# Sample state updates from 32 rows on two banks, rows moved by 0/1 products, and another order of waits

### What does this kernel compute?

```python
# mLSTM, per sample: kc*g are 4 weighted keys of 128, vc 4 values of 256
C_new = C * decay[..., None, None] + jnp.einsum('bshd,bshv->bhdv', kc * g, vc)
# retention, per sample
S_new = S * chunk_decay[:, None, None] + jnp.einsum('bshd,bshv->bhdv', kc * into, vc)
```

### What was edited?

The two blocks of rows, keys and values, become one tile kvst. For each head, two products with a 0/1 matrix (pickA, pickR, built once by ScalarE) spread the 96 rows of kvst, so that the 12 rows of each sample come to stand on one block of 32 partitions, four samples in each of two halves; ScalarE copies both from PSUM into kvR. A sample's update is then a product over the 32 rows of its block. Updates are issued so that neighbours stand on different blocks and write different banks, after all their banks are free. kgm and its GpSimd pass are gone. Further: some tiles at the start of two phases get banks 6, 7 and 3 instead of the ring of three; the values' high parts are written earlier in the retention heads; VectorE does some convolution taps behind the state updates, and some splits, evictions and a state update at other places; GpSimd's back of a head comes one head later.

```diff
 RINGS = {"mix": (4, 5, 6, 7), "five": (3, 4, 5, 6, 7)}
+SPARE = {START["even"] + 3: 6, START["even"] + 4: 7, START["odd"] + 3: 3}
...
         phase = TILES[t][0]
-        use(t, (t - START[phase]) % (3 if phase in ("even", "odd") else 4))
+        use(t, SPARE.get(t, (t - START[phase]) % (3 if phase in ("even", "odd") else 4)))
...
         job(f"ao0{h}", "act", "five")
+        spread_jobs(job, "a", h)
         tile(T0 + BODY + 4 * h + 1)
...
         job(f"aos{h}", "dve", "five")
-        for b in range(4):
+        for b in PAIRED[0]:
             job(f"ass{h}.{b}", "dve", "five")
         tile(T0 + BODY + 4 * h + 3)
-        for b in range(4, NB):
+        for b in PAIRED[1]:
             job(f"ass{h}.{b}", "dve", "five")
...
             late_states(job, h - 1, "five")
+        spread_jobs(job, "r", h)
         tile(group_tile(h, 1))
...
 EARLY_STATES, LATE_STATES = (1, 3), (5, 7)
+PAIRED = ((0, 2, 1, 3), (4, 6, 5, 7))
 VALUE = [START["even"] + n for n, (kind, _) in enumerate(EVEN) if kind == "v"]
...
     return START["odd"] + LEAD + 4 * h + step
+
+
+def spread_jobs(job, kind, h):
+
+    for s in range(2):
+        job(f"{kind}sl{h}.{s}", "act", "five")
...
         kg = att.take("kg", [P, 2, 2, P])
-        kgm = att.take("kgm", [P, NB, P], F32R)
+        kvR = att.take("kvR", [P, 2, P + AV + 2], F32R)
+        att.at += 4 * (P * NB - 2 * (P + AV + 2)) - 16
         at_num = att.at
...
         kgs = att.take("kgs", [P, P])
-        kst = att.take("kst", [P, P], F32R)
-        vst = att.take("vst", [P, AV + 2], F32R)
+        kvst = att.take("kvst", [P, P + AV + 2], F32R)
+        kst, vst = kvst[:, 0:P], kvst[:, P:P + AV + 2]
         stats = att.take("stats", [P, 3, 6])
...
         foldR = even.take("foldR", [P, NS], F32R)
+        pickA = even.take("pickA", [P, 2, P], F32R)
+        pickR = nc.alloc_sbuf_tensor_at("pickR", [P, 2, P], F32R, offset=at_cst + 4 * CONSTS["drop"][0])
+        PICKS = {"a": pickA, "r": pickR}
         drop = nc.alloc_sbuf_tensor_at("drop", [P, BLK], F32R, offset=at_cst + 4 * CONSTS["drop"][0])
...
-        resets_in, kgm_ready, cm_ready = sem("resets_in"), sem("kgm_ready"), sem("cm_ready")
+        resets_in, pick_ready, cm_ready = sem("resets_in"), sem("pick_ready"), sem("cm_ready")
         x_in = [sem(f"x_in{i}") for i in range(PIECES_X)]
...
                 mm(out[:, 0:w], Sp[:, h % 2, 0:P], values_a(h, 0), start=True, stop=True).then_inc(mix_done, 1)
+                spread_rows("a", h, h)
+
+            def spread_rows(kind, h, hg):
+
+                if h == 0:
+                    pe.wait_ge(pick_ready, 1 if kind == "a" else 2)
+                pe.wait_ge(klo_ready, hg + 1)
+                pe.wait_ge(vst_ready, hg + 1)
+                w = P + (AV + 2 if kind == "a" else CV)
+                for s in range(2):
+                    out = free_bank(f"{kind}sl{h}.{s}")
+                    mm(out[:, 0:w], PICKS[kind][STACK, s, :], kvst[STACK, 0:w], start=True, stop=True).then_inc(mix_done, 1)
...
             def updates_a(h, bs):
-                pe.wait_ge(kgm_ready, h + 1)
-                pe.wait_ge(vst_ready, h + 1)
-                for b in bs:
-                    out = free_bank(f"ass{h}.{b}")
-                    mm(out[:, 0:AV + 2], kgm[STACK, b, :], vst[STACK, 0:AV + 2], start=True, stop=True).then_inc(mix_done, 1)
+                wait_empty(pe, f"asl{h}.1")
+                outs = [free_bank(f"ass{h}.{b}") for b in bs]
+                for b, out in zip(bs, outs):
+                    row = QUAD[b // 2]
+                    mm(out[:, 0:AV + 2], kvR[row, b % 2, 0:P], kvR[row, b % 2, P:P + AV + 2], start=True, stop=True).then_inc(mix_done, 1)
...
                 sample_out_a(h)
-                updates_a(h, range(4))
+                updates_a(h, PAIRED[0])
                 tiles([t + 3], operand_of(0))
-                updates_a(h, range(4, NB))
+                updates_a(h, PAIRED[1])
...
             def updates(h, ends):
-                hg = AH + h
-                pe.wait_ge(kgm_ready, hg + 1)
-                pe.wait_ge(vst_ready, hg + 1)
-                for b in ends:
-                    out = free_bank(f"rss{h}.{b}")
-                    for i in range(2):
-                        last = mm(out[:, i * CV:(i + 1) * CV], kgm[STACK, b - 1 + i, :], vst[STACK, 0:CV],
-                                  start=True, stop=True)
-                    last.then_inc(mix_done, 1)
+                wait_empty(pe, f"rsl{h}.1")
+                outs = [free_bank(f"rss{h}.{b}") for b in ends]
+                for i in range(2):
+                    for b, out in zip(ends, outs):
+                        row = QUAD[b // 2]
+                        last = mm(out[:, i * CV:(i + 1) * CV], kvR[row, i, 0:P], kvR[row, i, P:P + CV], start=True, stop=True)
+                        if i:
+                            last.then_inc(mix_done, 1)
...
                     updates(h - 1, LATE_STATES)
+                spread_rows("r", h, AH + h)
                 group(h, 1)
...
                     s.do(act(kg[:, hg % 2, g, :], b[:, g * P:(g + 1) * P], ACT.Copy, scale=wk(g, P)))
-                if hg:
-                    eng.wait_ge(kgm_ready, hg)
+                if h:
+                    wait_job(eng, f"{kind}sl{h - 1}.1")
                 for dst in (kst[ROW[0]], kst[ROW[2]], kgs[0:NS]):
                     s.do(act(dst, b[0:NS, TP:TP + P], ACT.Copy, scale=wk(2, NS)), mix_act if dst.dtype == F32 else kst_hi)
+
+            def picks(to):
+
+                s.do(act(to[STACK], cst[STACK, 0:2 * P].rearrange("p (s c) -> p s c", s=2), ACT.Copy, scale=0.0))
+                s.settle()
+                for x in range(2):
+                    s.do(act(to[STACK, x, :].rearrange("p (i u) -> p i u", u=NS)[:, :, 0:3 * TS].rearrange("p i (j t) -> p i j t", t=TS),
+                             ident[STACK, 0:3 * NS].rearrange("p (j i s t) -> p s i j t", j=3, i=4, s=2)[:, x], ACT.Copy),
+                         pick_ready if x else None)
+
+            def spread_out(kind, h):
+
+                w = P + (AV + 2 if kind == "a" else CV)
+                for x in range(2):
+                    wait_job(eng, f"{kind}sl{h}.{x}")
+                    s.do(act(kvR[:, x, 0:w], mb(f"{kind}sl{h}.{x}")[:, 0:w], ACT.Copy), mix_act)
...
             s.do(act(identR[:], ident, ACT.Copy), drop_ready)
+            picks(pickA)
             def finish(t):
...
                 if h:
-                    wait_job(eng, f"ass{h - 1}.{NB - 1}")
+                    wait_job(eng, f"asl{h - 1}.1")
                 for row in ROW[0:2]:
...
                 product(f"ao0{h}", num[:, h % 2, 0, 0:AV + 1])
+                spread_out("a", h)
                 step_a(t + 2)
...
                 split(last_chunk(t) + 3)
+            picks(pickR)
             eng.wait_ge(rope_ready, 2 * CH)
...
                     weights("r", h + 1, hg + 1)
+                wait_empty(eng, f"rv{2 * h + 1}")
+                if h:
+                    wait_job(eng, f"ros{h - 1}")
+                for row in ROW[0:2]:
+                    s.do(act(vst[row, 0:CV], rvA[0:NS, h, 2, :], ACT.Copy), vst_hi)
                 step(h, 1)
...
                 product(f"ro0{h}", num[:, hg % 2, 0, 0:CV])
+                spread_out("r", h)
                 if h > 1:
...
                 product(f"rsp{h}", pout[:, hg % 2, 0:CV])
-                if h:
-                    wait_job(eng, f"rss{h - 1}.{NB - 1}")
-                for row in ROW[0:2]:
-                    s.do(act(vst[row, 0:CV], rvA[0:NS, h, 2, :], ACT.Copy), vst_hi)
                 samples_high(h, hg)
...
                 t = T0 + BODY + 4 * h
-                step_a(t, urgent=(lambda: updates_a(h - 1, range(4, NB))) if h else None)
+                def last_updates():
+                    updates_a(h - 1, PAIRED[1])
+                    taps_of(t - 3)
+
+                step_a(t, urgent=last_updates if h else None)
                 if h == 0:
...
                     sample_out_a(h)
-                    updates_a(h, range(4))
+                    updates_a(h, PAIRED[0])
                 step_a(t + 3, taps=False, urgent=samples)
-                if h + 1 < AH:
-                    taps_of(t + 1)
-            step_a(T0 + FILL, urgent=lambda: updates_a(AH - 1, range(4, NB)))
+
+            evacuate(T0 + FILL - 1)
+            updates_a(AH - 1, PAIRED[1])
+            taps_of(T0 + FILL - 2)
             taps_of(T0 + FILL - 3)
...
             back("a", AH - 2)
+            split(place(T0 + FILL, 0)[0] + 3)
             masked_scores(0)
...
             normalise("a", AH - 1, AH - 1)
-            split(place(T0 + FILL + 1, 0)[0] + 3)
...
             back("a", AH - 1)
+            split(place(T0 + FILL + 1, 0)[0] + 3)
...
             def last_states(i, behind_split):
-                for b_ in {(1, True): (3, 4), (2, False): (5, 6), (3, False): (7,)}.get((i, behind_split), ()):
```

(13 more changed lines are left out.)

### Where does the old version spend its time?

One profiled execution on the slowest core, in us unless ns is written; L12 is line 12 of the kernel. 1 busy time (PEld: TensorE's weight loads), 2 busy tenths in 40 slices (PEclk: granted clock), 3 DMA queues, 4 the chain that ended last, 5 costly groups with the idle time before them and its releaser, 6 DMA issues.

```text
span 981.2 us, 19121 instructions
## 1 busy us (share of the span) xinstructions
PE 965.9 (98%) x7184; PEld 925.0 (94%) x7184; DVE 747.2 (76%) x1356; ACT 572.5 (58%) x983; POOL 363.3 (37%) x587
## 2 busy tenths in 40 slices
PE   8999999999999999999999999999999999999997
PEld 7998888777999999999999999999999999999996
DVE  6876799989959998874468757777676799898542
ACT  7537767885547566564443466667555666565431
POOL 3103233200046777750026512322322577777101
PEclk9999999999999999999999999999999999999998
DMA  8563564456574454455447547666645454444541
GB/s 302 178 252 129 160 197 153 156 199 198 185 252 153 170 173 166 159 179 179 165 138 246 204 135 237 204 205 218 222 147 204 150 172 165 159 171 151 194 145 49
DMA packets 65115, 177.20 MB, mean 181 GB/s; under 512 B 6064, under 2 KB 24240, under 8 KB 65024
## 3 DMA queue, kind: packets, MB, share of 16 engines
q1 hardware_dynamic: 64736, 174.86, 53.4%
q0 software_dynamic: 288, 1.12, 0.3%
HBM read 154.92 MB, written 21.05 MB: 179 GB/s over the span
## 4 chain that ended last, share of the span: by engine, by line
PE 72%; DVE 3%; ACT 1%; issue 0%; DVEq 0%; ACTq 0%
PE bank L820 22%; PE bank L822 22%; PE bank L821 22%; PE bank L891 1%; PE bank L1180 1%; PE bank L1213 1%; DVE wl L1722 1%; PE bank L1186 1%; PE bank L898 0%; PE bank L1191 0%; PE bank L903 0%; PE bank L1196 0%; PE bank L1195 0%; PE bank L1192 0%; DVE sts L2110 0%
## 5 line engine op out<-in xcount | busy, mean ns | idle before, releaser
L1285 ACT ACTIVATE wh<-raw 128x1024 fp32r<-128x1024 f32 x257 | 271.2, 1057 | 288.9 <-PE bank L822 275.4
L1722 DVE TENSOR_TENSOR wl<-raw,wh 128x1024 fp32r<-128x1024 f32 x257 | 317.6, 1237 | 131.4 <-ACT wh L1285 130.2
L820 PE MATMUL bank<-hH,wh 128*128 128x288 f32 x1144 | 344.4, 301 | 1.9 <-DVE qT L1758 1.7
L821 PE MATMUL bank<-hL,wh 128*128 128x288 f32 x1144 | 337.4, 295 | 0.0
L822 PE MATMUL bank<-hH,wl 128*128 128x288 f32 x1144 | 336.6, 294 | 0.0
L820 PEld LDWEIGHTS bank<-hH,wh 128*128 128x128 f32 x1144 | 214.5, 188 | 5.0 <-DVE qT L1758 2.1
L821 PEld LDWEIGHTS bank<-hL,wh 128*128 128x128 f32 x1144 | 215.0, 188 | 0.6
L822 PEld LDWEIGHTS bank<-hH,wl 128*128 128x128 f32 x1144 | 215.3, 188 | 0.0
L1853 DVE SCALAR_TENSOR_TENSOR cy<-pad,vec,cy 128x304 f32<-128x304 f32 (+1 forms) x212 | 143.1, 676 | 4.6 <-ACT cy L1337 0.6
L2340 POOL COPY pad<-fst 128x16 f32<-128x16 f32 x88 | 94.4, 1077 | 67.5 <-DVE cy L1853 67.5
L820 PE MATMUL bank<-upH,wh 128*128 128x288 f32 x352 | 104.4, 297 | 0.0
(11 more groups left out here) (348 smaller groups left out, 1596.1 us busy)
## 6 DMA issues: line engine op xcount, KB each, us to landing
raw<-wts SPq DMA_DIRECT2D x257, 512.0 KB, 3.3
st<-r_in SPq DMA_DIRECT2D x9, 512.0 KB, 7.4
r_out<-st SPq DMA_DIRECT2D x9, 512.0 KB, 4.6
st<-c_in SPq DMA_DIRECT2D x8, 514.0 KB, 6.1
c_out<-st SPq DMA_DIRECT2D x8, 514.0 KB, 5.3
sts<-h_in SPq DMA_DIRECT2D x12, 256.0 KB, 4.6
h_out<-sts SPq DMA_DIRECT2D x12, 256.0 KB, 3.4
st3r<-r_in SPq DMA_DIRECT2D x4, 512.0 KB, 6.9
```

Source lines behind the costliest of these rows:

```text
L820: mm(out, h, xh, start=(k == 0), stop=False)
L821: mm(out, h, xl, start=False, stop=False)
L1285: s.do(act(wh[:, c % RING, :], raw[:, c % RING, :], ACT.Copy), hi_ready)
L1722: do(tt(wl[:, c % RING, :], raw[:, c % RING, :], wh[:, c % RING, :].bitcast(F32), ALU.subtract), lo_ready)
```

### How long did it take before?

| | before |
|---|---|
| median of 3 runs | 983.34 us (983.23 to 983.6) |
| the profiled execution | 983.1 us |
| its span | 981.2 us |
| PE busy | 965.9 us (98%) |
| DVE busy | 747.2 us (76%) |
| ACT busy | 572.5 us (58%) |
| POOL busy | 363.3 us (37%) |
| mean granted TensorE clock | 0.997 |

### Faster or slower?

New time over old: 1.0185, so slower.

The changed kernel took 1001.96 us (median of 4 runs, 1000.68 to 1002.41) against 983.47 us before: a ratio of 1.0185, 95% interval 1.0173 to 1.0197. It is 18.5 us slower.

The account below looks back on a forecast made before the run. TensorE, busy for 98% of the span, was taken to bound the kernel: 983.3 - 1 (products) - 4.5 (waits that go) + 7.7 (waits that come) = about 985.5 us, between 978 and 992.

Parts of the forecast that it names:

- the pairs: TensorE's updates: if two on different rows and banks run side by side, 48 pairs cost 5.6 to 6.4 us, not 11.2.
- the retention heads' waits: Second row-moving product waits for a bank ScalarE empties late: about 1 us in six heads, 1.3 in the first, 7 to 8.
- The row moves: On TensorE, 24 row-moving products of 384 or 386 columns cost about 0.175 us each by width, 4.2 us.
- The wait that was missed: First mLSTM head, second row-moving product: the prediction named no wait for its bank and gave it no term.
- The waits that go: mLSTM turn back (2.5 us), fourth tile (1.7 us) and smaller waits: moved taps and spare banks give back about 4.5 us.

### Why was the prediction wrong?

Forecast were 985.5 us and a range of 978 to 992; it became 1001.96 us, 18.5 us slower than before. The main cause is that TensorE, which has no slack in this kernel, was given 24 row-moving products that save it nothing, and was made to wait for them where they stand. Moving them behind the next weight tile in all heads but the last retention head, with nothing else changed, took the time from 1001.96 to 992.63 us: half of the loss is where they were put. Much of the other half lies in what they add: at the distances in the traces, 24 moves of 0.175 us and 24 groups of updates that are each 0.05 to 0.06 us dearer make 5.5 us, an estimate.

Two steps of the forecast failed: the pairs, 6.5 us by that estimate (1 us saved was booked, 5.5 us are added), and a wait in the first mLSTM head that the sum put at nothing, 5.9 us by the run that put only the mLSTM heads' row moves later. The pairs alone would not have left the range, as the prediction itself gave 5 us for their failing, which makes 990.5 us. A gain from the new order came out 3.3 us too high, the retention heads' waits 3 to 4 us too high. With these four put right the sum is 997 to 998 us; the last 4 to 5 us are not explained.

- **Products side by side: the first step that failed.** The prediction took 48 pairs on different rows and banks to cost 5.6 to 6.4 us instead of 11.2, which would pay for the row moves. In the trace four 32-row updates take 0.43 to 0.44 us, four 96-row updates before took 0.47. With the updates put in an order in which neighbours share their rows, the four still take 0.43 us, and the kernel 991.55 us against 992.63. So the pairs give nothing; as the group also starts later behind the product before it, it costs 0.05 to 0.06 us more than the masked one. Whether the products run one after the other or the loading of their keys sets the pace was not tested. The Trainium skill, "TensorE: Matmul & The Clock Gate", Part 3, states that products on distinct row groups run concurrently, 3.07 times as fast for four of 512 columns. For these fp32r products, pairs of 256 columns, the trace shows no such gain, and the measurement decides.
- **The row moves.** The two of a retention head were priced at 0.35 us and measure 0.35 us where they stand without waits (619.09 to 619.44). That size was right. Two moves and two dearer groups together are 0.46 us in each of the eight retention heads. Once the waits are gone, a head's period is still 0.60 us longer than the old 20.0 us, and 0.46 of that is theirs.
- **The waits in the retention heads.** The prediction saw that the second row move takes the bank of the head's first product and that ScalarE, with two copies put ahead of its split, empties it late. The mechanism is right: with the moves taken out of the way, the stretch from the prompt's product to the next weight tile fell from 1.98 to 1.06 us. The size was 7 to 8 us, about 1 us a head; it measures 0.57 us in a steady head (1.98 - 1.06 - 0.35), 4.8 us in all by the trace and 3.4 us between medians. ScalarE was counted right: the bank is empty 1.64 us behind the start of the prompt's product, 1.7 were forecast. TensorE was not: it was to be ready 0.7 us behind that start, but the updates alone end 1.06 us behind it, since the pairs save nothing.
- **The wait that was missed: the second step that failed.** In the first mLSTM head the second row move takes a bank that held gate weights, which ScalarE reads only after a table load and the next weight split. TensorE stood 3.57 us, and then the granted clock was 0.50, so that the next weight tile took 5.7 us instead of 3.4. Moving the mLSTM heads' row moves alone brought 1001.96 down to 996.02 us. The prediction looked at the ring of banks only for the retention heads, and its sum has nothing for this wait.
- **The waits that go.** The new order of waits was booked with 4.5 us. Put alone on the kernel before, it gives 1.2 us (982.28 against 983.47). The two waits that it was to take away, 2.5 us behind VectorE's state updates and 1.7 us at the fourth tile, do vanish, and 3.3 us are won by the last mLSTM head. But TensorE then waits 0.99 us for ScalarE's copies in front of the SSD pairs (products of the Mamba-2 heads), the granted clock falls to 0.50 from 180 to 184 us, and 0.6 us are left.

What stays open: some 9 us remain above the kernel before with the row moves put later, 7.8 us in the run that was traced. Of these, 4.7 us lie over the retention heads (156.3 us from the first head's first to the last head's sample product, 151.6 before) and 2.3 us before them. In the changed kernel's trace there are waits of 1.6 and 1.0 us in the SSD part which the kernel before has not; in front of the first, VectorE stood 4.0 us for the store of mLSTM states. VectorE stands as long for it with the new order alone (4.0 us, 0.8 before), so the order brings that. But there TensorE does not wait, and the stretch from the first SSD pair to the first SSD state product takes 46.7 us, as before, where the changed kernel takes 50.8. Why was not tried.

### What carries over to other kernels?

On an engine that is busy for 98% of the span, price every product that only moves data in full, and count on no overlap between small products until a trace of the same type and width shows it by the distance to the next product. When jobs are added to a ring of banks, go through every place they stand at, the first head too, and ask which job held each bank and when its reader comes to it; a weight tile put in between may be all it needs. A gain in a stretch is only kept if the engine does not wait for the next one behind it.

### What did the runs show of the hardware?

- Two fp32r products of 32 rows by 256 columns, on different blocks of rows and different banks, take 0.22 us by the distance to the next tile (0.43 for four), as much as two on the same block: 0.11 us each, where one of 96 rows takes 0.117.
- In front of a group on 32 rows the product before, on 96 rows, takes 0.21 us to the next start (612.08 to 612.29) where it took 0.12 before a group on 96 rows (599.58 to 599.70). The banks of that group had been emptied by then (the later at 610.34 us), so these 0.09 us are no wait for a bank. The Trainium skill, "TensorEngine Tiling (Array Packing)", Key Properties, states that a change of the tiling mode drains TensorE. The 0.09 us fit that, but no run shows the drain by itself: in the records the group's first load of keys also starts only with its first product, while before it ran beside the product ahead.
- A wait of 3.57 us in a stretch where TensorE had otherwise run without a break was followed by a granted clock of 0.50 (1.2 GHz), and the tile behind it took 5.7 us instead of 3.4. A wait of 2.98 us in the last retention head, in the run with that head's row moves put later, was followed by 0.50 as well (734 to 738 us). The level of 0.50 also came, from 180 to 184 us of the run with the new order alone, after waits of no more than 0.99 us with short products between them (TensorE busy for 1.02 of 2 us from 176 to 178).
